# Normalising v's rows on ScalarE instead of VectorE, with the shift made ahead of the previous tile's mixing

**Profile.** How to read it: one execution, slowest core, us unless ns; L and a number is a source line. 1 busy time by engine, 2 the same in 40 slices (tenths; PEclk the granted TensorE clock), 3 DMA queues, 4 the chain that set the end, 5 groups by cost and what they waited for, 6 DMA issues and landing times.

```text
span 893.6 us, 12679 instructions; the slowest of 8 cores (889.0 to 893.6 us)
## 1 busy us (share of the span) xinstructions
PE 829.8 (93%) x4256; PEld 402.6 (45%) x4256; DVE 447.1 (50%) x680; ACT 297.6 (33%) x573; POOL 80.1 (9%) x72
## 2 busy tenths in 40 slices
PE   1768999997999789999999999999999999999995
PEld 1324495443448334444444444444444444444442
DVE  3358655689765467666643333333333333334457
ACT  2653125457784144443211111111111111114454
POOL 3036003234201000000010000100000100000000
PEclk9969967999999899999999999999999999999998
DMA  9970906002969974445579000290000830000124
GB/s 178 208 234 1 142 1 95 1 1 41 208 104 169 177 116 72 85 79 108 95 106 154 1 1 1 34 144 0 1 1 1 125 53 1 0 2 39 56 95 189
DMA packets 79294, 69.68 MB, mean 78 GB/s; under 512 B 52064, under 2 KB 64352, under 8 KB 78976
## 3 DMA queue, kind: packets, MB, share of 16 engines
q0 software_dynamic: 22032, 34.11, 25.8%
q1 hardware_dynamic: 57200, 34.76, 16.3%
HBM read 82.01 MB, written 8.39 MB: 101 GB/s over the span
## 4 chain that ended last, share of the span: by engine, by line
PE 82%; DMA 9%; DVE 4%; issue 2%; ACT 1%; POOL 1%; SPq 1%; DVEq 0%; ACTq 0%; POOLq 0%
PE psB L518 40%; PE psA L518 38%; DMA sb_w_glu<-w_in 3%; DMA sb_hnT<-sb_hs 3%; DMA sb_h<-x 2%; DMA sb_PT<-sb_P 1%; DVE sb_hs L1179 1%; PE psB L629 1%; PE psA L630 1%; PE psA L629 1%; PE psB L630 1%; ACT sb_junk L853 1%; ACT L858 0%; DVE sb_h L1392 0%; PE psA L656 0%
## 5 line engine op out<-in xcount | busy, mean ns | idle before, releaser
L1392 DVE TENSOR_TENSOR sb_h<-psB,sb_h 128x512 f32<-128x512 f32 x111 | 75.9, 690 | 64.2 <-PE psB L518 64.2
L853 ACT ACTIVATE sb_junk<-sb_h 128x1024 bf16<-128x1024 f32 x63 | 66.5, 1055 | 73.9 <-DVE sb_h L1392 60.2
L1524 DVE TENSOR_TENSOR sb_hmid<-psB,sb_sg 128x512 bf16<-128x512 f32 x44 | 30.4, 691 | 111.8 <-PE psB L518 108.3
L518 PE MATMUL psB<-sb_wd,sb_hmid 128*128 128x512 bf16 x357 | 85.2, 379 | 1.1 <-DVE sb_hmid L1524 1.1
L518 PE MATMUL psA<-sb_hnT,sb_wg 128*128 128x512 bf16 x360 | 85.0, 379 | 0.0
L1524 DVE TENSOR_TENSOR sb_hmid<-psA,sb_sg 128x512 bf16<-128x512 f32 x44 | 30.4, 692 | 109.0 <-PE psA L518 98.5
L1105 ACT ACTIVATE sb_sg<-psA 128x512 f32<-128x512 f32 x45 | 26.8, 597 | 172.3 <-PE psA L518 172.3
L1105 ACT ACTIVATE sb_sg<-psB 128x512 f32<-128x512 f32 x43 | 25.7, 597 | 172.6 <-PE psB L518 169.1
L518 PE MATMUL psA<-sb_hnT,sb_wu 128*128 128x512 bf16 x352 | 83.2, 379 | 0.0
L518 PE MATMUL psB<-sb_hnT,sb_wu 128*128 128x512 bf16 x352 | 83.2, 379 | 0.0
L518 PE MATMUL psA<-sb_wd,sb_hmid 128*128 128x512 bf16 x347 | 82.9, 379 | 0.0
(11 more groups left out here) (169 smaller groups left out, 1025.5 us busy)
## 6 DMA issues: line engine op xcount, KB each, us to landing
sb_h<-x SPq DMA_DIRECT2D x16, 512.0 KB, 12.1
out<-sb_yb SPq DMA_DIRECT2D x15, 512.0 KB, 2.7
sb_wg<-ffn_w_gate_up POOLq DMA_DIRECT2D x2, 1536.0 KB, 20.2
sb_wu<-ffn_w_gate_up POOLq DMA_DIRECT2D x2, 1536.0 KB, 30.1
sb_wd<-ffn_w_down POOLq DMA_DIRECT2D x2, 1536.0 KB, 37.3
sb_wg<-ffn_w_gate_up POOLq DMA_DIRECT2D x2, 1280.0 KB, 13.9
sb_wu<-ffn_w_gate_up POOLq DMA_DIRECT2D x2, 1280.0 KB, 21.7
sb_wd<-ffn_w_down POOLq DMA_DIRECT2D x2, 1280.0 KB, 27.4
```

Of the source, the lines that this page charges most:

```text
L518: i = pe.matmul(out, lhsT=l, rhs=r, start=(j == 0), stop=(j == m - 1))
L853: i = act.activation(out=junk[:], in_=k.h[:, g, :], func=AF.Square, accum_out=k.stat_t[:, si, g:g + 1])
L1392: i = dve.tensor_tensor(out=k.h[:, g, hf * 512:(hf + 1) * 512], in0=b.f32(), in1=k.h[:, g, hf * 512:(hf + 1) * 512], op=ALU.add)
L1524: dve.tensor_tensor(out=k.hmid[i % 2][:, c, :], in0=b.f32(), in1=k.sgb[m % 2][:], op=ALU.mult).then_inc(b.out, 1)
```

**Timings so far.**

| | us |
|---|---|
| time, median of 3 runs | 897.87 |
| lowest and highest of the runs | 895.63, 959.75 |
| profiled execution, its own time | 894.99 |
| its span on the slowest core (core 2) | 893.6 |
| TensorE busy in the span | 829.8 (93%) |
| VectorE busy | 447.1 (50%) |
| ScalarE busy | 297.6 (33%) |
| GpSimd busy | 80.1 (9%) |
| VectorE, normalising v (L1345), 16 instructions | 11.2 |

**Computes.**

```python
def gmlp_group(zu, zv, ln_g, ln_b, w_s, b_s):
    u = jax.nn.gelu(zu)
    v = layernorm(jax.nn.gelu(zv), ln_g, ln_b)      # mean and variance over 512 channels
    vh = v.reshape(bsz, s // CHUNK, CHUNK, GM_HEADS, GM_HEAD_DIM)
    mixed = einsum('hts,bnshd->bnthd', lower_triangle(w_s), vh)
    return u * (mixed + b_s)
# h = x + concat(conv_group(za, zg), gmlp_group(zu, zv)) @ w_out
# h = h + cross_attention(rmsnorm(h), mem);  h = h + swiglu(rmsnorm(h));  y = rmsnorm(h)
```

**Patch.** ScalarE normalises v's four blocks as v * rstd + shift, one Identity activation for each, directly behind the rstd of the tile. VectorE's part becomes one instruction for a tile, shift = -mean * rstd on 128x4 elements. In VectorE's list this one instruction of tile t + 1 stands ahead of `mixed(t)`, where the four normalising instructions stood behind it; for the last tile it stands ahead of `ln_scale(0)`. In ScalarE's list the last tile's rstd, with its normalising, stands ahead of `ln_apply(0)`, where it stood behind.

```diff
+    k.nmv = flag("v_shift")
+    k.nmv_t = [tile("nmv%d" % i, p + 1888 + 32 * i, [128, 4], F32) for i in range(2)]
@@ rstd_v(t), ScalarE
         i = act.activation(out=k.rsv_t[t % 2][:], in_=k.lnv_t[t % 2][:], func=AF.Exp, scale=-0.5)
         i.then_inc(k.rsv.sem, k.rsv.hit(t))
+        act.wait_ge(k.nmv.sem, k.nmv.count(t))
+        for s in range(4):
+            gv = k.gv_t[:, 4 * (t % 2) + s, :]
+            i = act.activation(out=gv, in_=gv, func=AF.Identity, scale=k.rsv_t[t % 2][:, s:s + 1],
+                               bias=k.nmv_t[t % 2][:, s:s + 1])
+            i.then_inc(k.vh.sem, k.vh.hit(t, s))
@@ ScalarE's list
     gelu_v(3)
+    rstd_v(3)
     ln_apply(0)
-    rstd_v(3)
     ln_rstd(1)
@@ v_normal(t), VectorE
+        dve.wait_ge(k.mv.sem, k.mv.count(t, 3))
         dve.wait_ge(k.rsv.sem, k.rsv.count(t))
-        for s in range(4):
-            gv = k.gv_t[:, 4 * (t % 2) + s, :]
-            i = dve.tensor_scalar(out=gv, in0=gv, scalar1=k.mv_t[t % 2][:, s, 0:1], scalar2=k.rsv_t[t % 2][:, s:s + 1],
-                                  op0=ALU.subtract, op1=ALU.mult)
-            i.then_inc(k.vh.sem, k.vh.hit(t, s))
+        i = dve.scalar_tensor_tensor(out=k.nmv_t[t % 2][:], in0=k.mv_t[t % 2][:, :, 0], scalar=-1.0, in1=k.rsv_t[t % 2][:],
+                                     op0=ALU.mult, op1=ALU.mult)
+        i.then_inc(k.nmv.sem, k.nmv.hit(t))
@@ VectorE's list
     v_rows(1)
+    v_normal(1)
     mixed(0)
-    v_normal(1)
     variance(0)
     v_rows(2)
+    v_normal(2)
     mixed(1)
-    v_normal(2)
     variance(1)
     v_rows(3)
+    v_normal(3)
     ln_scale(0)
     mixed(2)
-    v_normal(3)
     ln_scale(1)
```

**Forecast.** The prediction took TensorE to bound the stage; VectorE's waits for rstd and ScalarE's delays summed to 2.8 + 1.5 + 1.5 + 2.2 = 8 us, from 897 to 905 us, 8 times in 10 between 899 and 910.

**Outcome.** New time over old: 1.0105, so slower.

| | before | after |
|---|---|---|
| time, median | 896.75 us | 904.73 us (903.93 to 906.24) |
| ratio of the times | | 1.0105, 95% interval 1.0082 to 1.0127 |
| span of the slowest core | 893.6 us (core 2) | 904.0 us (core 6) |
| TensorE / VectorE / ScalarE busy | 829.8 / 447.1 / 297.6 us | 826.4 / 438.8 / 309.8 us |
| stage: start of v's matmuls of tile 1 to the first projection | 53.5 us | 62.4 us |

A forecast was written before the change was run, and what follows sets the result against it.

The forecast's parts named there:

- the normalising on VectorE was hidden: VectorE's normalising is mostly hidden behind TensorE, so taking it away buys little by itself; no size given.
- A first wait of TensorE of 2.8 us: Behind mixed(0): a gap of about 1.8 us from the rstd wait, about 1 us from tile 1's later moments.
- A second wait of 1.5 us: Tile 2's wait for rstd stands ahead of mixed(1) and adds about 1.5 us.
- 2.2 us more in the third wait: Last tile's rstd wait ahead of ln_scale(0) and mixed(2), on the chain to the projection, adds 2.2 us.
- Another 1.5 us from ScalarE delaying VectorE's rows of the last tile: After tile 2's wait, ScalarE, later with u and the sums, delays VectorE's next rows by another 1.5 us.
- TensorE sets the pace behind the stage and gives nothing back: Behind the stage TensorE sets the pace, so the 8 us lost are not recovered.
- the sum of 8 us: Whole stage: 2.8 + 1.5 + 1.5 + 2.2 = 8 us later.
- The four activations: ScalarE's four new activations should cost about 2.4 us, like the four for u, and hold up u's GELU.
- The strongest case for the other side: ScalarE answers inside the slack, less VectorE work shortens the chain ahead of the projection; gap stays 5.14 us, time 897 us.
- the slack of 0.67 us: Between the end of mixed(0)'s eviction at 169.63 us and TensorE going on at 170.30: 0.67 us of slack.

**Why the prediction was right.**

The prediction was 905 us, and the kernel took 904.73 us, against 896.75 us before. The main cause is the one forecast: VectorE works in order, and the shift made it wait about 2 us for ScalarE's rstd ahead of the evictions for which TensorE stands ready; ScalarE's normalising ahead of u's GELU adds to it. With the shift made without rstd, so that VectorE need not wait for it, the kernel was 0.36% above the one before instead of 1.05%; with ScalarE's normalising cut to 16 of 512 columns alone, 0.78%; with both, 0.14%. In the stage from v's matmuls of tile 1 to the first projection, where the loss arose, these are 56.9, 59.6 and 54.3 us, against 53.5 before and 62.4 after.

Step by step, with TensorE's timeline of all eight cores (its first wait is ahead of the sums for the convolution's layer norm of tile 0, the second ahead of those of tile 1, the third ahead of the projection):

- That the normalising on VectorE was hidden and its removal buys nothing: right. VectorE's busy time fell by 8 us, and the kernel got slower.
- A first wait of TensorE of 2.8 us, 1.8 from the wait for rstd and 1.0 from tile 1's rows coming late: right. It was 2.81 to 3.24 us on the eight cores. With ScalarE's activations cut short it was 1.92, so the share of the late rows is 0.9; with the wait for rstd taken away it was 0.72 to 1.30 us.
- A second wait of 1.5 us: right, 1.56 to 1.66.
- 2.2 us more in the third wait from the last tile's wait for rstd: right. Between the last moments and the evictions VectorE idled 2.04 us and worked 0.16 us on the shift.
- Another 1.5 us from ScalarE delaying VectorE's rows of the last tile: mis-sized, it was 0.3. The third wait grew from 5.14 to 7.64 us, by 2.5 and not by the 3.7 of both terms. The rows did start late: on core 6 at 197.89 us, 7.6 us later than before, where TensorE had gone on from the second wait 6.4 us later, so 1.2 us late by ScalarE. But their moments ended only 6.7 us later than before: with its inputs waiting, VectorE ran the first two additions back to back and stepped from one block to the next in 1.57 us (201.94 to 203.51), where TensorE's pace had held it to 1.73 (195.60 to 197.33 before). (The differences are taken from the start of v's matmuls of tile 1, which on core 6 after came 0.48 us earlier than on core 2 before.) A late engine that was not at its limit catches up, and the forecast left that out.
- TensorE's clock had no term in the forecast and should have had one. Behind the first wait it fell to its lower level on five of eight cores, and the stage took about 1.7 us more there (62.4 to 62.7 us against 60.8). The profile before showed the price: the wait of 5.14 us ahead of the projection was followed by matmuls at 1.87 us for four instead of 1.03.
- That TensorE sets the pace behind the stage and gives nothing back: right for the part from the first projection to the matmuls of the cross-attention memory's keys, 62.2 to 63.6 us before and 62.1 to 62.9 after. From there to the end the cores took 622 to 623 us before and 619 to 626 after. A part of that spread is TensorE's waits for two DMA transfers (hnT and PT), 8.9 us on the shortest core and 12.8 on the longest; the rest was not explained.

Two rows of the kernel before on core 2, of ScalarE's rstd and VectorE's use of it in tile 1, and the first row of the last tile on VectorE:

```profile
166.77 0.20 ACT L973 ACTIVATE sb_rsv<-sb_lnv 128x4 f32<-128x4 f32 x1
...
169.55 2.31 DVE L1345 TENSOR_SCALAR sb_gv<-sb_gv,sb_mv,sb_rsv 128x512 bf16<-128x512 bf16 x4
...
190.75 0.69 DVE L1324 TENSOR_TENSOR sb_gz<-psA,sb_bv 128x512 f32<-128x512 f32 x1 [0.25 <-PE psA L518]
```

So the sum of 8 us was right in part by luck, as two errors, +1.2 for the late rows and -1.7 for the clock, nearly cancelled: the waits make 6.9 us; each of the two new ones also cost 0.16 us of overlap between matmuls, which makes 7.2 (60.76 us on core 2 against 53.56 before); and the clock makes it 8.9 on most cores. The number itself was luck in part too: the forecast counted 8 us from 897, while the median before that the ratio rests on is 895.63 us and the loss 9.1, so that a base 1.4 us too high made up for a sum 1.1 us too low.

The four activations were put at 2.4 us, like the four GELUs of u, and took 2.93. The Trainium skill, in "ScalarE: Activation LUTs", section "What ACT_TABLE_LOAD costs", gives an ACTIVATE a fixed part of 186 ns that grows by about 93 ns with each per-partition operand, and 0.833 ns an element, and lets activations that follow each other overlap by about 93 ns. The estimate by that page, with a scale and a shift as such operands, is 2.92 us for four of 512 columns and 1.26 us for four of 16; the traces show 2.93 and 1.27, so they agree.

The strongest case for the other side was that ScalarE answers inside the slack of 0.67 us. It did not: the answer took 1.98 to 2.04 us in every tile: a table load of 1.28 us, Ln and Exp at 0.2 us each, and some 0.3 us between the instructions and engines.

The new order by itself is not the cause. With the work moved but both lists in the old order, the kernel was 0.95% slower than before: now ScalarE idled 3.06 us for the shift, and VectorE later 9.08 us for ScalarE's sums. With the new order and the normalising still on VectorE it was 1.29% slower. Before, VectorE asked for tile 1's rstd 2.6 us after ScalarE had it (done at 166.97 us, used at 169.55), and ScalarE needed nothing back. The moved work makes ScalarE need a result of VectorE that needs one of ScalarE, within one tile, and neither of the two places in the lists that were tried hides both ways; whether a third would was not tried.

The Trainium skill, in "Perfetto Trace Analysis", section "Optimizing Scalar/DVE Operations", says that an operation that both engines can do is faster on VectorE where that has a performance mode, and that moving it may pay where VectorE is saturated. The traces agree with what it says of time: four blocks took VectorE 1.38 us undisturbed and ScalarE 2.93 (that a performance mode is the reason, no run here shows). VectorE, busy for 50% of the span, was not saturated, and the move did not pay.

**What to carry to other kernels.**

Before moving work to an idler engine, draw the round trips: an operation split so that each engine waits for the other inside one tile costs the trip (here 2 us a tile) wherever its list has no slack, even if both engines are half idle. Place a wait by what stands behind it in the same list: if that is what the limiting engine waits for, the wait is paid in full, less the slack that the trace shows. Here 0.67 us lay between the last eviction and TensorE's next matmul, and only 0.31 of it was slack: when TensorE waits, it still starts 0.36 us after the eviction ends (172.44 to 172.80 us in the kernel after). And price a new idle stretch of TensorE twice, by its length and by the slower matmuls that may follow it.

**What the runs showed of the hardware.**

- The same idle stretch of TensorE did not always bring its clock down. After 2.81 to 3.24 us in the kernel after the granted clock fell on five cores and stayed at 2.4 GHz on three. In the run with the new order and nothing moved, waits of 2.7 and 2.5 us left it alone on six cores and brought it down behind both on two (65.6 us of stage instead of 62.2). With the work moved and the old order it fell on two cores behind two waits of 1.1 to 1.2 and 0.89 us with only 32 short matmuls between them: the next 32 matmuls took 8.7 us there and 7.07 elsewhere. Behind the single wait of 1.9 us ahead of the first sums, with ScalarE's work cut short, it fell on no core.
- VectorE normalised four blocks of 128x512 bf16 in 1.38 us where GpSimd was idle, and in 2.31 and 3.75 us where GpSimd was at work beside it. With the new order and nothing moved it took 1.38 us in every tile, and the kernel was slower all the same: the longer time had lain off the path (before, VectorE still waited for TensorE behind it, 0.47 and 0.25 us ahead of the rows of tiles 2 and 3, and behind the start of the projection TensorE ran without a wait).
